# First output weights of the mixer split one stage ahead, and 128 bytes of padding under the conv feed-forward's buffers

## The edit

The first two weight tiles of w_out_2 are loaded and split in the attention stage: loads at its start, the two ScalarE copies after its unit m = 3, the two GpSimd subtractions after its preparation of masks. The buffers for them (raw, high, low, two of each) are laid under `mixer`, where the conv feed-forward's u, v and first o weights lay before them. Tiles 2 and 3 go to the gate buffers, unused at that time, and all eight first activation splits come ahead of them on ScalarE. A tensor of 128 bytes a partition that nothing uses is laid between q_lo and the buffers of the conv feed-forward. With it the split weights of `middle` lie at 160 modulo 256, z_hi at 160, z_lo at 32; the tensors of the last stage stay at 160.

```diff
+class OutWeights:
+
+
+    def __init__(self, c, st, d):
+        self.c, self.d = c, d
+        self.raw = [c.sb(st, f"o_raw{h}", [P, KT * P]) for h in range(2)]
+        self.hi = [c.sb(st, f"o_hi{h}", [P, KT * P], F32R) for h in range(2)]
+        self.lo = [c.sb(st, f"o_lo{h}", [P, KT * P], F32R) for h in range(2)]
+
+    def signals(self):
+        self.loaded, self.hi_s, self.lo_s = (self.c.sem(n) for n in ("wo_first_loaded", "wo_first_hi", "wo_first_lo"))
+
+    def sync(self, sp):
+        for n in range(2):
+            sp.dma_start(self.raw[n][:, :], self.d["w_out_2"][n]).then_inc(self.loaded, 16)
+
+    def scalar(self, act):
+        act.wait_ge(self.loaded, 32)
+        for n in range(2):
+            self.c.nc.scalar.copy(self.hi[n][:, :], self.raw[n][:, :]).then_inc(self.hi_s, 1)
+
+    def gpsimd(self, pool):
+        for n in range(2):
+            pool.wait_ge(self.hi_s, n + 1)
+            self.c.nc.gpsimd.tensor_tensor(self.lo[n][:, :], self.raw[n][:, :], f32(self.hi[n][:, :]), ALU.subtract)\
+                .then_inc(self.lo_s, 1)
+        pool.wait_ge(self.lo_s, 2)
...
-        o_raw = [c.sb(st, f"o_raw{h}", [P, KT * P]) for h in range(2)]
-        o_hi = [c.sb(st, f"o_hi{h}", [P, KT * P], F32R) for h in range(2)]
-        o_lo = [c.sb(st, f"o_lo{h}", [P, KT * P], F32R) for h in range(2)]
+        o_raw, o_hi, o_lo = first_out.raw, first_out.hi, first_out.lo
...
+        def wo_parts(n):
+            return (g_hi[n - 2], g_lo[n - 2]) if n in (2, 3) else (o_hi[n % 2], o_lo[n % 2])
+
+        def buffer_free(n):
+            return n - 3 if n in (4, 5) else n - 1
...
                 def load_wo(n):
-                    if n >= 2:
-                        sp.wait_ge(wo_lo_s, n - 1)
+                    if n >= 4:
+                        sp.wait_ge(wo_lo_s, n - 3)
...
                 def weights_wo(n):
-                    pool.wait_ge(wo_hi_s, n + 1)
-                    if n >= 2:
-                        pool.wait_ge(wo_done, n - 1)
-                    nc.gpsimd.tensor_tensor(o_lo[n % 2][:, :], o_raw[n % 2][:, :], f32(o_hi[n % 2][:, :]),
-                                            ALU.subtract).then_inc(wo_lo_s, 1)
+                    hi, lo = wo_parts(n)
+                    pool.wait_ge(wo_hi_s, n - 1)
+                    if n >= 4:
+                        pool.wait_ge(wo_done, buffer_free(n))
+                    nc.gpsimd.tensor_tensor(lo[:, :], o_raw[n % 2][:, :], f32(hi[:, :]), ALU.subtract)\
+                        .then_inc(wo_lo_s, 1)
...
-                pe.wait_ge(wo_lo_s, 2)
                 for k in range(KT):
                     pe.wait_ge(m_lo_s, k + 1)
                     for n in range(2):
...
                 def weights_wo(n):
-                    act.wait_ge(wo_loaded[n % 2], 16 * (n // 2) + 16)
-                    if n >= 2:
-                        act.wait_ge(wo_done, n - 1)
-                    nc.scalar.copy(o_hi[n % 2][:, :], o_raw[n % 2][:, :]).then_inc(wo_hi_s, 1)
+                    act.wait_ge(wo_loaded[n % 2], 16 * (n // 2))
+                    if n >= 4:
+                        act.wait_ge(wo_done, buffer_free(n))
+                    nc.scalar.copy(wo_parts(n)[0][:, :], o_raw[n % 2][:, :]).then_inc(wo_hi_s, 1)
...
-                for k in range(HALF):
+                for k in range(KT):
                     split(0, k)
-                weights_wo(0)
-                weights_wo(1)
-                for k in range(HALF, KT):
-                    split(0, k)
+                weights_wo(2)
+                weights_wo(3)
...
-                    if n + 2 < N:
+                    if 4 <= n + 2 < N:
...
+class FfnWeights:
+
+    def __init__(self, c, st):
+        self.u_hi, self.u_lo, self.v_hi, self.v_lo, self.o_hi, self.o_lo = (
+            c.sb(st, f"ffn_{n}", [P, KT * P], F32R) for n in ("u_hi", "u_lo", "v_hi", "v_lo", "o_hi", "o_lo"))
...
     q_hi, q_lo = (c.sb(mixer, n, [P, 4, T2], F32R) for n in ("q_hi", "q_lo"))
+    c.sb(mixer, "mixer_pad", [P, 32])
     with ExitStack() as st:
         with ExitStack() as early:
             o_hi1, o_lo1 = (c.sb(early, n, [P, KT * P], F32R) for n in ("o_hi1", "o_lo1"))
         w_raw = [c.sb(st, f"w_raw{i}", [P, KT * P]) for i in range(2)]
         z_hi, z_lo = (c.sb(st, n, [P, KT, T2], F32R) for n in ("z_hi", "z_lo"))
-        w_hi = {n: c.sb(st, f"{n}_hi", [P, KT * P], F32R) for n in "uv"}
-        w_lo = {n: c.sb(st, f"{n}_lo", [P, KT * P], F32R) for n in "uv"}
-        o_hi0, o_lo0 = (c.sb(st, n, [P, KT * P], F32R) for n in ("o_hi0", "o_lo0"))
+        w_hi, w_lo = {"u": parts.u_hi, "v": parts.v_hi}, {"u": parts.u_lo, "v": parts.v_lo}
+        o_hi0, o_lo0 = parts.o_hi, parts.o_lo
...
+        first_out.signals()
         with nc.Block() as block:
+            @block.sync
+            def _(sp):
+                first_out.sync(sp)
...
                 for t in (*k_hi, *k_lo):
                     nc.gpsimd.memset(f32(t[:, 0:FRONT]), 0.0).then_inc(prep, 1)
                 nc.gpsimd.memset(v_pad[:, 0:FRONT], 0.0).then_inc(prep, 1)
+                first_out.gpsimd(pool)
...
                     if m + AHEAD < UNITS:
                         exp(m + AHEAD)
+                    if m == 3:
+                        first_out.scalar(act)
...
-        with ExitStack() as mixer:
-            q_hi, q_lo = middle(c, d, work, xs, mixer)
-            window_attention(c, q_hi, q_lo, work, work)
-        c.end_stage()
-        mixer_out_ffn(c, d, work, xs)
+        with ExitStack() as outer:
+            with ExitStack() as early:
+                parts = FfnWeights(c, early)
+            first_out = OutWeights(c, outer, d)
+            with ExitStack() as mixer:
+                q_hi, q_lo = middle(c, d, work, xs, mixer, parts)
+                window_attention(c, q_hi, q_lo, work, work, first_out)
+            c.end_stage()
+            mixer_out_ffn(c, d, work, xs, first_out)
```

More of the change, by code:

```diff
@@ L1233, in _, with mixer_out_ffn @@
                 rounds(dve, body)
-def mixer_out_ffn(c, d, work, xs):
+class OutWeights:
[19 more added lines that the diff above has]
+        pool.wait_ge(self.lo_s, 2)
+def mixer_out_ffn(c, d, work, xs, first_out):
     nc = c.nc
@@ L1311, in load_o @@
                     sp.dma_start(o_raw[h][:, :], d["w_ff2"][p * 2 + h]).then_inc(o_loaded[h], 16)
-                load_wo(0)
-                load_wo(1)
+                load_wo(2)
+                load_wo(3)
                 load_i(0)
-                for n in range(2, 6):
+                for n in range(4, 6):
                     load_wo(n)
@@ L1325, in _ @@
                 for h in range(2):
-                    sp.wait_ge(wo_lo_s, N)
+                    sp.wait_ge(wo_lo_s, N - 2)
                     sp.dma_start(o_raw[h][:, :], d["w_ff2"][h]).then_inc(o_loaded[h], 16)
@@ L1397, in mixer_step @@
                     ks = slice(k * P, (k + 1) * P)
-                    return three_products(nc, bank(n), o_hi[n % 2][:, ks], o_lo[n % 2][:, ks],
+                    hi, lo = wo_parts(n)
+                    return three_products(nc, bank(n), hi[:, ks], lo[:, ks],
                                           m_hi[:, k, span[n // KT]], m_lo[:, k, span[n // KT]], k == 0, k == KT - 1)
                 def mixer(n):
-                    pe.wait_ge(wo_lo_s, n + 1)
+                    pe.wait_ge(wo_lo_s, n - 1)
                     if n >= 4:
@@ L1902, with middle @@
 XR, YR, KV, Q = range(0, 4), range(4, 8), range(8, 10), range(10, 14)
-def middle(c, d, work, xs, mixer):
+class FfnWeights:
+    def __init__(self, c, st):
+        self.u_hi, self.u_lo, self.v_hi, self.v_lo, self.o_hi, self.o_lo = (
+            c.sb(st, f"ffn_{n}", [P, KT * P], F32R) for n in ("u_hi", "u_lo", "v_hi", "v_lo", "o_hi", "o_lo"))
+def middle(c, d, work, xs, mixer, parts):
     nc = c.nc
@@ L2919, in middle, with window_attention @@
     return q_hi, q_lo
-def window_attention(c, q_hi, q_lo, kv, o):
+def window_attention(c, q_hi, q_lo, kv, o, first_out):
     nc = c.nc
```

## The computation

```python
    # first block, its end
    x = x + gt_m * dsa_mixer(...)                 # ends in @ a_w_o, 1024 x 1024
    h = rmsnorm(x, g_ffn[i]) * (1 + sc_f) + sh_f
    u, v = jnp.split(h @ f_w_in, 2, axis=-1)      # conv feed-forward, D_FF = 2816
    u = conv(u, conv_w) + conv_b
    x = x + gt_f * ((gelu(u) * v) @ f_w_out)
    # second block
    h = concatenate([meta, rmsnorm(x, g_final)])
    z = rmsnorm_2(h, g_pre_mix) @ w_in            # q, k, v, xr, yr
    mix = concatenate([window_attention(q, k, v), gelu(yr) * rg_lru(conv(xr))]) @ w_out
    h = h + rmsnorm_2(mix, g_post_mix)
    u = rmsnorm_2(h, g_pre_ffn)
    f = square(relu(u @ w_ff1)) @ w_ff2           # w_ff1 1024 x 4096, w_ff2 4096 x 1024
    h = h + rmsnorm_2(f, g_post_ffn)
```

## Where the time went without the edit

| | before |
|---|---|
| time, median of 3 (lowest to highest) | 2732.94 us (2731.5 to 2735.8) |
| profiled execution: its own time / its span | 2732.78 us / 2731.0 us |
| busy, share of the span | PE 88%, PEld 74%, DVE 51%, ACT 32%, POOL 20% |
| matmuls | 11671 recorded |
| 884 to 1496 us (conv feed-forward) | granted clock 1.00; nine rounds of a pair of feature tiles, 288 matmuls in each |
| 2040 to 2584 us (last feed-forward) | granted clock 1.00; PE busy 68.0 of 68 us in every slice |
| 1904 to 1972 us (mixer output) | granted clock 0.97; ACT 31.2, DVE 23.2, POOL 33.1 us busy |
| mixer output, matmuls with weights o_hi | TensorE idle 18.8 us in 3 waits for the low weight part |
| ends | attention's last TensorE product starts 1873.8; last stage's first activation split starts 1877.1 us |

### One profiled run, no edit

One profiled execution on the slowest core, in us unless ns is written; L12 is line 12 of the kernel. 1 busy time (PEld: TensorE's weight loads), 2 busy tenths in 40 slices (PEclk: granted clock), 3 DMA queues, 4 the chain that ended last, 5 costly groups with the idle time before them and its releaser, 6 DMA issues. The chain is left out here.

```text
span 2731.0 us, 31480 instructions
## 1 busy us (share of the span) xinstructions
PE 2415.5 (88%) x11671; PEld 2026.0 (74%) x11671; DVE 1399.7 (51%) x2301; ACT 881.9 (32%) x1357; POOL 547.0 (20%) x311
## 2 busy tenths in 40 slices
PE   2868935999799999999999998976999999999996
PEld 1656934888677777777777798965878888888885
DVE  6348885666344444444444458555464433333346
ACT  2135642554423122222222257265532111111211
POOL 0100002221323222222222121101412222222222
PEclk8978557999999999999999999988999999999997
DMA  6001400000421111111111010001211111111111
GB/s 248 24 16 64 153 30 24 12 12 1 147 85 47 47 47 46 46 46 46 46 46 48 23 39 31 24 1 57 98 47 47 48 53 46 46 54 46 46 31 62
DMA packets 44881, 141.85 MB, mean 52 GB/s; under 512 B 5728, under 2 KB 9984, under 8 KB 44672
## 3 DMA queue, kind: packets, MB, share of 16 engines
q1 hardware_dynamic: 44800, 140.77, 15.3%
HBM read 134.98 MB, written 5.77 MB: 52 GB/s over the span
## 5 line engine op out<-in xcount | busy, mean ns | idle before, releaser
L404 PE MATMUL down<-g_hi,o_hi 128*128 128x512 f32 (+1 forms) x880 | 345.8, 393 | 19.0 <-DVE x L2682 13.1
L406 PE MATMUL down<-g_hi,o_lo 128*128 128x512 f32 (+1 forms) x880 | 342.8, 390 | 0.0
L405 PE MATMUL down<-g_lo,o_hi 128*128 128x512 f32 (+1 forms) x880 | 342.6, 389 | 0.0
L404 PEld LDWEIGHTS down<-g_hi,o_hi 128*128 128x128 f32 x880 | 167.1, 190 | 62.6 <-DVE x L2682 21.5
L1744 DVE TENSOR_TENSOR relu<-relu 128x1024 f32<-128x1024 f32 x32 | 39.6, 1237 | 331.0 <-ACT relu L1605 330.9
L406 PEld LDWEIGHTS down<-g_hi,o_lo 128*128 128x128 f32 x880 | 166.8, 190 | 35.1
L405 PEld LDWEIGHTS down<-g_lo,o_hi 128*128 128x128 f32 x880 | 167.1, 190 | 34.0
L404 PE MATMUL up<-m_hi,i_hi 128*128 128x512 f32 x480 | 187.3, 390 | 1.3 <-DVE m_lo L1732 1.3
L406 PE MATMUL up<-m_hi,i_lo 128*128 128x512 f32 x480 | 186.8, 389 | 0.0
L405 PE MATMUL up<-m_lo,i_hi 128*128 128x512 f32 x480 | 186.8, 389 | 0.0
L1759 DVE TENSOR_TENSOR work<-down,work 128x512 f32<-128x512 f32 x224 | 147.4, 684 | 56.9 <-PE down L406 56.9
(11 more groups left out here) (437 smaller groups left out, 5605.6 us busy)
## 6 DMA issues: line engine op xcount, KB each, us to landing
ada<-in_ada_w SPq DMA_DIRECT2D x32, 512.0 KB, 3.6
i_raw<-in_w_ff SPq DMA_DIRECT2D x32, 512.0 KB, 3.5
o_raw<-in_w_ff SPq DMA_DIRECT2D x32, 512.0 KB, 3.4
work<-in_f_w_u SPq DMA_DIRECT2D x22, 512.0 KB, 3.5
work<-in_f_w_v SPq DMA_DIRECT2D x22, 512.0 KB, 3.6
work<-in_f_w_out SPq DMA_DIRECT2D x22, 512.0 KB, 4.3
ada_row<-in_ada_rows SPq DMA_DIRECT2D x16, 512.0 KB, 9.7
wo_raw<-in_a_w_o SPq DMA_DIRECT2D x16, 512.0 KB, 3.6
```

The costliest lines, as they stand in the source:

```text
L404: nc.tensor.matmul(out, w_hi, x_hi, start=start, stop=False)
L405: nc.tensor.matmul(out, w_hi, x_lo, start=False, stop=False)
L406: return nc.tensor.matmul(out, w_lo, x_hi, start=False, stop=stop)
```

## Expected

TensorE was taken to bound the kernel where the change acts. From 2733 us, 13 us for the early split and 13 us for the padding gave 2707 us, range 2697 to 2722 us; 2720 us if the weights' offset is not the cause.

## Measured

Change in run time: -0.43%.

The change took 2721.06 us (median of 9 runs, 2718.18 to 2726.5) against 2732.94 us (9 runs, 2730.11 to 2735.8): a ratio of 0.9957, 95% interval 0.9947 to 0.9967. That is 11.9 us less, inside the range given (2697 to 2722 us); 26 us less were forecast. The profiled execution took 2721.14 us, its span is 2719.3 us.

The account below looks back on a forecast made before the run.

Parts of the forecast that it names:

- The early split: Start of the last stage and mixer output: weights split ahead save 10 us plus most of 4.3 us, net 13 us.
- The second term: Mixer output: tiles 2 and 3, with buffers of their own, save most of 4.3 us of later waits.
- The third: Attention stage: two more ScalarE copies of 1.04 us each give back 1 to 2 us.
- The step that failed: Conv feed-forward: weights moved from 32 to 160 modulo 256 make about 3500 products 4.9 ns faster, 17 us, 13 net.
- The size of that step: Conv feed-forward, 884 to 1496 us: 2592 products at 231.3 ns against 226.4 ns in the last feed-forward, so 4.9 ns each.
- this kind of loss: Conv feed-forward: fixed latencies behind the VectorE wait, 12.4 us of idle, eat part of 17 us, leaving 13 us.

## Afterwards

### Why the prediction was right in one half and wrong in the other

**Where the gain of 11.9 us comes from.** From the early split of the weights: the wait at the start of the last stage fell from 14.49 to 4.59 us, and in the traces the stretches that the split touches are 12.5 us shorter in all. Without the padding the kernel took 2718.4 us against 2734.4 us in its session, and with the padding alone 2734.7 us against 2734.4 us (ratio 0.9998, 0.9989 to 1.0007). Of the 16 us without the padding, the trace puts 13.0 us on the stretches of the early split and 2.8 us on the conv feed-forward, where the buffers laid for the split had moved most of the weights; a difference to the 11.9 us of the whole change is not shown, as the two intervals overlap.

**The early split was forecast at 13 us and shows 12.5 us in the trace.** Forecast were 10 us at the start of the last stage, most of another 4.3 us of waits in the mixer output (the multiplication by w_out_2), and 1 to 2 us given back in the attention stage. Measured: 9.8 us, 5.8 us and 3.1 us. The second term was larger because a wait of 3.84 us that vanished had also been followed by 3 us in which TensorE ran at half rate (products every 0.43 us instead of every 0.23 us; granted clock of 1904 to 1972 us 0.97 before, 1.00 after). The third was larger because only ScalarE's copies had been counted, and they cost what was forecast (one wait of TensorE 2.16 us long instead of 0.78 us); GpSimd's subtractions held up two VectorE operations of 0.17 and 0.15 us for 2.25 and 2.34 us, and with the subtractions put off the attention stretch fell from 96.4 to 94.7 us.

**The step that failed: "if the weights' offset is the cause, about 3500 products gain 4.9 ns", 13 us after a part lost to VectorE's wait.** The prediction saw that all products of the conv feed-forward, with weights at 32 modulo 256, were slower (393 to 395 ns) than those of the last feed-forward with weights at 160 (389 ns), and took the weights' own place for the cause, since the moving data lay at either place. What the runs show in its place is the weights' start against the moving operand's. The down products had gate tensors at 160 and weights at 32, and the padding brought the two together: 395 to 390 ns. Without the padding, one pair of the down weights lay at 160 and the other at 32, and their products took 389 to 390 ns and 394 ns in one and the same kernel. The u and v products read z, and the padding moves z by the same 128 bytes as their weights: the distance stayed what it was, and so did the time of a product (393 to 396 ns before, 392 to 395 ns after). With their weights at 160 and z left where it was, in the kernel without the padding, they took 393 to 394 ns as well. z's rows are 4,176 bytes long and so start 80 bytes further modulo 256 from tile to tile, which the prediction had left out; no place of the weights agrees with all of them. That u and v can be as fast as the others was shown by reading z at 160 modulo 256, like the weights (other columns than the computation wants, so for the timing only): blocks of 48 fell from 11.14 to 10.88 us, and the kernel took 2714.4 us against 2734.4 us before in the same session. Moved by 128 bytes, with all else the same, the blocks took 11.20 us and the kernel 2724.9 us. A hint stood in the trace of before: products with ckv and their weights both at 32 took 389 to 390 ns, so weights at 32 are not slow in themselves.

**The size of that step rested on a wrong count.** The prediction took 884 to 1496 us for nine rounds, 2592 products, and had 231.3 ns each. The trace has 2562 products there, as a round (two blocks of 48 each of u, v and down) lasts 68.8 us: 234.0 ns each without the waits, and that is a mean of two kinds. The u and v products follow each other every 232.2 ns (a block of 48 in 11.15 us); the down products take 238 ns (12.12 us less 0.69 us of waits), and with the padding still 234 ns. So a part of their distance to the 226.4 ns of the last feed-forward is not the layout's, and a single gain of 4.9 ns on all products was not in the rows.

**What the down products gained was eaten.** With the padding alone, the wait for VectorE in the 18 down blocks between 884 and 1496 us rose from 12.4 to 14.7 us, 0.13 us a block, and a block of 48 down products shrank from 12.12 to 12.04 us where its products alone gave 0.21 us (11.43 us before and 11.22 us after, waits taken off): VectorE adds the down outputs to x at its own pace. The prediction expected this kind of loss, but put it at 4 of 17 us; here it took some 60% of what the down blocks gained. The conv feed-forward ended up 2.0 us shorter.

**In the traced executions the last 2 us went to the clock.** Behind the conv feed-forward TensorE pauses 3.6 us at the end of a loop and then, in six of the seven kernels, runs at half rate for a while. Windows of 5 us, kernel before, then after (columns: stretch, length, busy and count of PE, PEld, DVE, ACT and POOL, granted clock, DMA share, GB/s):

```profile
1555.00:1560.00 5.00, 4.62 (x14) 3.71 (x15) 0.88 (x2) 0.72 (x1) 4.96 (x3) 0.66 0.00 0
...
1605.00:1610.00 5.00, 5.00 (x42) 5.00 (x41) 0.12 (x1) 0.88 (x2) 0.87 (x1) 0.97 0.30 105
```

```profile
1550.00:1555.00 5.00, 1.73 (x4) 1.47 (x5) 0.67 (x3) 2.62 (x3) 4.20 (x2) 0.71 0.00 0
1555.00:1560.00 5.00, 5.00 (x15) 3.88 (x15) 1.98 (x3) 1.17 (x2) 2.84 (x2) 0.61 0.00 0
...
1605.00:1610.00 5.00, 5.00 (x32) 5.00 (x32) 0.25 (x2) 0.27 (x1) 0.00 (x0) 0.67 0.35 105
```

Before, TensorE started again at 1555.38 us and had its full rate back at 1558.5 us; after, it started 2.1 us earlier, at 1553.27 us, and had it back at 1558.9 us. Counted in the timelines, 7 products ran at half rate there before and 13 after, and near 1610 us 11 and 14 narrower ones: 6 x 0.2 + 3 x 0.13 us, some 1.6 of the 2 us lost. The kernel with the padding alone shows 13 and 14 too and is 2.0 us longer in the same stretch; the early split without padding shows none (granted clock 1.00 from 1550 to 1560 us) and 11, and is 1.3 us shorter than before. Over all seven kernels the stretch goes with these counts: 253.9 to 254.3 us in the four with 13 products at half rate behind the pause, 251.9 and 252.1 us with 8 and 7, 250.8 us with none. That the half-rate stretches carry this loss is shown for these executions. Why they are long or short stays open: one execution of each kernel was traced, so the 2 us may as well fall differently in the next execution of the same kernel, and they are no cost of the padding that these runs establish.

### What to carry to other kernels

Weights split one stage ahead take most of the wait at a stage's start away (14.49 to 4.59 us here), and a pause of some microseconds that disappears can take a half-rate stretch with it; but look at what the two splitting engines do to the stage that they are put into, above all where GpSimd meets short VectorE operations on a chain. When one group of products is slower than another, compare how both of their operands lie, against each other, before moving one, and count the products of the stretch in the trace. What two thirds of the products would need here is a row length that is a multiple of 256 bytes, with z's tokens starting where the weights start; read that way they took 10.88 us a block, but a kernel that keeps z so and computes the right values was not run. And a TensorE gain in a stretch where VectorE sets the pace now and then has to be multiplied by what survives: here some 2 of 5 us.

### What the hardware showed that was not expected

- Full-size float32r products differ in rate with how far apart moving operand and weights start, modulo 256 bytes: 48 products took 10.88 us at a distance of 0 and 11.20 us at 128, with the same instructions and a granted clock of 1.00; weight loads took 188 ns (median) either way. The Trainium skill's page "TensorE: Matmul & The Clock Gate", section "Step-by-step: what each phase is for", says that TensorE has two independent SBUF read ports and that loading the next weights steals no read bandwidth from the running matmul. By that, the place of the weights should not matter to the running product; these runs show 3% at a distance of 128, and the measurement decides. Whether it is the weight load that costs the time was not tested.
- The distance does not give the pace product by product. With all at a distance of 128, the products follow each other after 237.5 and 229.1 ns by turns; with z's real rows in the kernel before, the one product in 24 whose distance is 0 was followed by the next after 230 ns, not after the 226.7 ns of the run where all have distance 0. And earlier in that kernel, products of cq_hi with weights that also lie at 32 modulo 256 had medians of 391 to 396 ns, not 389 ns. So two distances are measured, for streams of products that all have the same one, and a rule for mixed ones stays open.
- A VectorE operation on 4 columns lasted 2.25 us beside a GpSimd subtraction of 2.35 us, against 0.17 us alone.
- After one and the same pause of 3.6 us, none to 13 products ran at half rate (granted clock over 1555 to 1560 us: 1.00 in the kernel without padding, 0.66 before, 0.61 after), in kernels that differ by a few microseconds in when the pause comes.
